# A hybrid decoder layer: the first four tiles put in another order, and three transposes of each later tile moved from TensorE to the DMA engines

### What is the reference?

```python
h = rmsnorm(x, pre_g)                              # x: (2048, 1024) on one core
u, v, ag, q, k, bv, bg, lr = split(h @ w_in)       # 1024,1024,1024, 512,512, 1024,1024, 16 columns
# branch A: gMLP gating, chunks of 128 tokens, 8 groups of 128 channels
a = gelu(u) * (tril(w_s) @ layernorm(gelu(v)) + b_s) * silu(ag)
# branch B: gated linear attention, 4 heads, dk 128, dv 256, chunks of 64 tokens
log_a = log_sigmoid(lr @ w_a2 + b_a2) / 16
b = cumsum(log_a)                                  # inside a chunk
o = tril((q*exp(b-ref)) @ (k*exp(ref-b)).T) @ bv + (q*exp(b)) @ S
S = exp(b_last) * S + (k*exp(b_last-b)).T @ bv
b_out = rmsnorm(o per head) * silu(bg)
y = x + rmsnorm(concat(a, b_out) @ w_out, post_g)
```

### What does the change do?

It has two parts.

First, the order of the first four tiles. The block v0 is loaded first of the large weights, POOL issues its first weight load only after x(0) has landed, and v0's products stand between the gates; v1's take the place where v0's stood among the scores. SP's list of loads is in another order: the small `bng` and `lng` go early, and w_s, ln_b, b_s, x(4), post_g, x(0) and x(1) for the sum, and x(5) stand behind a wait for the block v1 and for `s_Ek` reaching 4. `square_o` of the first four tiles writes its unused squares to `t2` and not to `bo`, and its wait on `s_boT` goes. In the `av`/`ag` stage ScalarE does `silu_a(t-1)` before `norm_v(t)`. A table of ScalarE is loaded at the start by an Exp on a constant.

Second, from tile 5 on `hT`, from tile 4 to 14 `boT`, and from tile 4 on `kd` are made by a DMA transpose from SBUF to SBUF, issued by SP: 11 + 11 + 12 DMAs. `take_hT` and `take_boT` then work in place in SBUF, `take_kd` goes. The transposes of tiles 0 to 4 (`hT`), 0 to 3 and 15 (`boT`) and 0 to 3 (`kdT`) stay on TensorE.

The weights' layout, the sizes and the arithmetic are the same otherwise.

```diff
-WBLOCKS = [("lr", C_LR, 16), ("q", C_Q, 512), ("k", C_K, 512), ("v0", C_V, 512), ("v1", C_V + 512, 512),
+WBLOCKS = [("lr", C_LR, 16), ("v0", C_V, 512), ("q", C_Q, 512), ("k", C_K, 512), ("v1", C_V + 512, 512),
@@ sp_program, the start
+        sy.dma_start(out=bng[:, :], in_=bn_g[:, :]).then_inc(ld_bng, 16)
+        sy.dma_start(out=lng[:, :], in_=ln_g[:, :]).then_inc(ld_lng, 16)
+
+        sy.wait_ge(ld_w["v1"], 16)
+        sy.wait_ge(s_Ek, G)
         sy.dma_start(out=flat(wTf), in_=w_s[:, :]).then_inc(ld_wT, 16)
         sy.dma_start(out=flat(lnbB), in_=ln_b.partition_broadcast(128)).then_inc(ld_lnb, 16)
         sy.dma_start(out=flat(Qsb), in_=b_s.partition_broadcast(128)).then_inc(ld_bs, 16)
+        load_xn(G)
@@ sp_program, the loop
+        for t in range(G, ntiles):
+            if t > G:
+                sy.wait_ge(s_bo, t)
+                sy.dma_start_transpose(out=boT_[t - 1], in_=bo[:, :]).then_inc(ld_boT, 16)
+            if t + 1 < ntiles:
+                sy.wait_ge(s_hb, t + 2)
+                sy.dma_start_transpose(out=hTs[(t + 1) % G][:, :, :], in_=hb[:, :]).then_inc(ld_hT, 16)
+            if t + 2 < ntiles:
+                load_xn(t + 2)
...
+            sy.wait_ge(s_kdT, t + 1)
+            sy.dma_start_transpose(out=kd[:, :].rearrange("p (h d) -> p h d", h=4), in_=flat(kdT)).then_inc(ld_kd, 16)
+            store(t - 1)
+            if t + 1 < ntiles:
+                load_xr(t + 1)
@@ pe_program: keys_and_scores, attend, output
-            pktb = claim("kdT", t)[:, :].bitcast(BF16)
             te.wait_ge(s_kdT, t + 1)
...
-            te.wait_ge(s_kd, t + 1)
+            if t < G:
+                te.wait_ge(s_kd, t + 1)
+            else:
+                te.wait_ge(ld_kd, 16 * (t - G + 1))
...
+            if t >= G:
+                te.wait_ge(s_bo, t + 1)
             te.wait_ge(s_ao, t + 1)
@@ pe_program, the loop
-            if t > G:
-                transposed_bo(t - 1)
             output(t - 1)
-            if more:
-                transposed_h(t + 1)
@@ act_program
-            if 0 < t < G:
-                se.wait_ge(s_boT, t)
...
             gelu_v(t)
+            silu_a(t - 1)
             norm_v(t)
-            silu_a(t - 1)
@@ dve_program: take_hT, take_boT
+                ve.wait_ge(ld_hT, 16 * (t - G))
+                ptb = hTs[t % G][:, :, :]
...
+                ve.wait_ge(ld_boT, 16 * (t - G + 1))
+                pbtb = boT_[t]
@@ pool_program
+        ge.wait_ge(ld_x[0], 16)
+        load_weights(("lr", "v0"))
+        root_x(0)
+        load_weights(("q",))
```

More of the change, by code:

```diff
@@ L173, in build_nc @@
     EX_ = [EX[:, min(t, G)] for t in range(ntiles)]
-    squares = (bo[:, :], vb[:, :], flat(boT), flat(aoT))
+    squares = (sgB[:, :], vb[:, :], flat(boT), flat(aoT))
     sq_ = [squares[t] if t < G else hb[:, :] for t in range(ntiles)]
+    hb_ = [bo if t in (1, 3) else hb for t in range(ntiles)]
     vn = bo
@@ L340, in keys_and_scores @@
         def keys_and_scores(t):
-            pktb = claim("kdT", t)[:, :].bitcast(BF16)
             te.wait_ge(s_kdT, t + 1)
-            for h in range(4):
-                ins = te.transpose(out=pktb[:, h * 128:(h + 1) * 128], in_=kdT[:, h, :], identity=identb[:, :])
-            ins.then_inc(done("kdT", t), 1)
+            if t < G:
+                pktb = claim("kdT", t)[:, :].bitcast(BF16)
+                for h in range(4):
+                    ins = te.transpose(out=pktb[:, h * 128:(h + 1) * 128], in_=kdT[:, h, :], identity=identb[:, :])
+                ins.then_inc(done("kdT", t), 1)
             psc = claim("sc", t)
@@ L419, in constant_part @@
             ins.then_inc(done("Q", i), 1)
-        te.wait_ge(s_cast, 2)
[L423 to L427, removed]
+        te.wait_ge(s_cast, 1)
+        te.wait_ge(s_zero, 2)
+        transposed_h(0)
+        low_rank(0)
+        transposed_h(1)
+        te.wait_ge(s_cast, 2)
+        gate(0)
+        low_rank(1)
+        transposed_h(2)
+        by_token("v0", 0)
+        gate(1)
+        low_rank(2)
+        by_token("v0", 1)
+        transposed_h(3)
+        gate(2)
+        low_rank(3)
+        by_token("v0", 2)
+        gate(3)
+        by_token("v0", 3)
         for t in range(G):
@@ L586, in square_y @@
             se.activation(out=t2[:, :], in_=po[:, :], func=AF.Square, accum_out=stat[:, 32:33]).then_inc(s_ssy, 1)
-        square_x(0)
-        square_x(1)
-        square_x(2)
         se.wait_ge(s_zero, 1)
+        se.activation(out=stat[:, 39:40], in_=mhalf[:, 0:1], func=AF.Exp)
+        for t in range(G):
+            square_x(t)
+        se.wait_ge(s_zero, 2)
         copy_lr(0)
         log_decay(0)
[L595 to L601, removed]
+        copy_lr(1)
+        log_decay(1)
+        copy_v(0, 0)
+        copy_lr(2)
+        log_decay(2)
+        copy_v(0, 1)
+        copy_lr(3)
+        log_decay(3)
+        copy_v(0, 2)
+        decays_q(0)
+        decays_k(0)
+        copy_v(0, 3)
         decays_q(1)
@@ L756, in dve_program @@
         ve.tensor_copy(out=identb[:, :], in_=cst[:, K_ID:K_ID + 128]).then_inc(s_cast, 1)
+        mean_x(0)
+        scale_x(0)
+        mean_x(1)
+        ve.wait_ge(ld_gt, 16)
+        take_hT(0)
+        scale_x(1)
+        mean_x(2)
         ve.wait_ge(ld_wa2, 16)
@@ L759, in dve_program @@
         ve.tensor_copy(out=wa2x[0:17, :], in_=vg[0:17, 0:512]).then_inc(s_cast, 1)
[L760 to L772 removed]
+        scale_x(2)
+        take_hT(1)
+        mean_x(3)
+        scale_x(3)
+        take_hT(2)
+        ve.wait_ge(s_zero, 4)
+        sum_decays(0)
+        take_hT(3)
+        for t in range(1, G):
+            sum_decays(t)
         take_q(0)
```

100 lines of the change are left out of this document (42 added, 58 removed).

### What does the profiler show before the change?

The page is one execution under the profiler, slowest core; times in us unless marked ns, Lnnn a source line. Parts: engine busy times, 40 slices in busy tenths (PEclk is TensorE's granted clock), DMA queues, the critical chain, the costliest instruction groups (busy, mean ns, idle before and its releaser), DMA issues.

```text
span 595.6 us, 13810 instructions; the slowest of 8 cores (593.4 to 595.6 us)
## 1 busy us (share of the span) xinstructions
PE 527.7 (89%) x5280; PEld 363.2 (61%) x5328; DVE 275.9 (46%) x580; ACT 281.0 (47%) x510; POOL 249.8 (42%) x269
## 2 busy tenths in 40 slices
PE   0439988889969989999999999999999999999974
PEld 0329545668634766858576767667584857676751
DVE  0535536543024355636464545555464646454450
ACT  2333244444603555464637364645636463745430
POOL 2297033244333454353525353444445352635331
PEclk9999999999979999999999999999999999999988
DMA  8999999592021311111120211111121211001000
GB/s 172 221 183 179 190 180 162 77 158 53 1 72 70 107 72 39 72 36 73 35 73 1 73 36 37 72 39 72 36 73 36 73 32 73 6 37 37 1 37 35
DMA packets 12626, 45.14 MB, mean 76 GB/s; under 512 B 1665, under 2 KB 1793, under 8 KB 12562
## 3 DMA queue, kind: packets, MB, share of 16 engines
q0 software_dynamic: 4464, 16.81, 18.0%
q1 hardware_dynamic: 8098, 27.44, 13.7%
HBM read 52.67 MB, written 8.39 MB: 103 GB/s over the span
## 4 chain that ended last, share of the span: by engine, by line
PE 79%; DVE 6%; issue 4%; POOL 4%; ACT 3%; DMA 2%; SPq 0%; DVEq 0%; ACTq 0%; POOLq 0%
PE pb L319 27%; PE pb L308 23%; PE po L407 19%; DMA vg<-b_a 2%; PE pb L330 1%; PE pb L298 1%; PE pb L392 1%; PE pb L361 1%; DVE bo L712 1%; PE po L378 1%; PE pb L384 1%; PE pb L337 1%; PE po L375 1%; PE pb L346 1%; ACT bo L572 1%
## 5 line engine op out<-in xcount | busy, mean ns | idle before, releaser
L884 POOL TENSOR_TENSOR uT<-uT,t 128x1024 f32<-128x1024 f32 x16 | 37.7, 2358 | 72.4 <-DVE t L742 69.7
L319 PE MATMUL pb<-hT,wi_ag 128*128 128x128 bf16 x1024 | 59.8, 219 | 3.5 <-ACT uT L558 3.5
L319 PEld LDWEIGHTS pb<-hT,wi_ag 128*128 128x128 bf16 x1024 | 58.3, 98 | 4.1 <-issue 3.8
L319 PE MATMUL pb<-hT,wi_au 128*128 128x128 bf16 x1024 | 59.8, 219 | 0.0
L319 PEld LDWEIGHTS pb<-hT,wi_au 128*128 128x128 bf16 x1024 | 57.8, 98 | 0.0
L308 PE MATMUL pb<-wi_av,hT 128*128 128x512 bf16 x253 | 57.2, 379 | 0.2
L308 PE MATMUL pb<-wi_v,hT 128*128 128x512 bf16 x241 | 55.0, 379 | 2.0 <-issue 1.7
L308 PE MATMUL pb<-wi_bg,hT 128*128 128x512 bf16 x241 | 54.9, 379 | 0.8
L407 PE MATMUL po<-wreg,aoT 128*128 128x512 bf16 x206 | 49.8, 386 | 2.6 <-POOL aoT L889 1.9
L898 POOL TENSOR_TENSOR xr<-xr,t 128x1024 f32<-128x1024 f32 x16 | 37.7, 2354 | 27.7 <-DVE t L752 27.7
L407 PE MATMUL po<-wreg,boT 128*128 128x512 bf16 x197 | 48.6, 379 | 0.6
(11 more groups left out here) (143 smaller groups left out, 911.5 us busy)
## 6 DMA issues: line engine op xcount, KB each, us to landing
xr<-x SPq DMA_DIRECT2D x16, 512.0 KB, 3.5
out<-xr SPq DMA_DIRECT2D x16, 512.0 KB, 2.6
xn<-x SPq DMA_DIRECT2D x12, 512.0 KB, 3.4
wreg<-w_out POOLq DMA_DIRECT2D x2, 2048.0 KB, 25.5
wreg<-x SPq DMA_DIRECT2D x4, 512.0 KB, 12.8
wi_v<-w_in POOLq DMA_DIRECT2D x2, 1024.0 KB, 22.6
wi_bg<-w_in POOLq DMA_DIRECT2D x2, 1024.0 KB, 24.9
wi_av<-w_in POOLq DMA_DIRECT2D x2, 1024.0 KB, 35.5
```

Source lines behind the costliest of these rows:

```text
L319: ins = te.matmul(pt[:, j * 128:(j + 1) * 128], lhsT=wi[what][:, c, j * 128:(j + 1) * 128], rhs=hT[:, c, :], start=(c == 0), stop=(c == 7))
L884: ge.tensor_tensor(out=uT[:, :, :], in0=uT[:, :, :], in1=t1, op=ALU.mult).then_inc(s_u1, 1)
```

### How fast was the old version?

| | |
|---|---|
| median of the runs | 598.26 us |
| the profiled execution, its own time | 597.02 us |
| its span on the slowest core, first to last instruction | 595.6 us |
| spans of the eight cores | 593.4 to 595.6 us |
| granted TensorE clock, mean of each core | 0.983 to 0.992 |
| busy share: TensorE, VectorE, ScalarE, GpSimd | 89%, 46%, 47%, 42% |
| DMA: share of 16 engines by the software queue (POOL), the hardware queue (SP) | 18.0%, 13.7% |

### What happened to the run time?

The kernel now needs 2.5% less time.

The median went from 598.04 us (597.12 to 598.54, 4 runs) to 582.90 us (581.58 to 583.93, 4 runs): ratio 0.9746, 95% interval 0.9722 to 0.977, so about 15.1 us faster where 15.7 were forecast. The profiled execution took 583.93 us against 597.02; its longest core spans 582.9 us.

The account below looks back on a forecast made before the run. TensorE's own list was taken to bound the later tiles, chains and loads the first 200 us. Front -2.2 and later tiles -13.4 took the profiled 597.02 to 581.4; adding 1.24 gave a 582.6 us median, range 576 to 589 (chance 0.54).

Parts of the forecast that it names:

- The transposes taken away: Later tiles: TensorE's chain loses 1.23 us in each of tiles 5 to 14, 13.4 us in all.
- L: Time from the source's end to a DMA transpose's landing: taken as 5 us for hT and boT, 4 for kd.
- The three dates: Later tiles: boT, hT and kd cause no wait if they land within 6.6, 7.2 and 6.4 us of their source.
- the rule of lateness, 2 x (L - 6.95): Later tiles: hT's and boT's delays add up, so beyond L = 6.95 us a tile loses twice the excess.
- the first rival: Later tiles: transposes land late at take_boT and take_hT, making the kernel slower, about 660 us at L = 10.5; chance 0.24.
- The front, x(4): Front: x(4), loaded behind SP's wait, lands at 79 us and holds attend(0), about 1 us later than before.
- the second rival: Front: x(4) lands at 65 us and attend(0) comes 13 us sooner, total 568 us; chance 0.11.
- The third rival: Later tiles gain but the front loses, with x(4) landing at 91 us, total 594 us; chance 0.08.
- the fourth: Later tiles don't shorten, as another engine takes over, total 595 to 598 us; chance 0.03.
- square_o: First tiles: without its wait on take_boT, 0.25 us is saved in each of three tiles, 0.7 in all.
- silu_a: av stage: put ahead of norm_v, it frees gelu_u sooner and removes TensorE waits of 2.63 and 0.88 us, saving 3.5.
- The clock after the long stand: Front: TensorE's 20 us stand ahead of attend(0) drops its clock to 1.2 GHz, costing perhaps 1 us.

Follow-up runs that it names:

- kd_on_pe: The kernel after, with kd transposed by TensorE again in every tile and its DMA dropped: 588.06 us, ratio 0.9812 to the kernel before.
- twice: The kernel after, with each DMA transpose of hT and boT done two times in a row, the second after the first landed: 587.14 us, ratio 0.982.
- Thrice: The kernel after, with each DMA transpose of hT and boT done three times in a row, each waiting for the one before: 668.82 us, ratio 1.1181.
- front_only: The new order of the first four tiles, with all transposes on TensorE as in the kernel before: 597.09 us, ratio 0.9969.
- x4_early: The kernel after, with the load of x(4) moved ahead of SP's waits for v1 and s_Ek: 572.85 us, ratio 0.9555.
- square_waits: The kernel after, with square_o waiting for take_boT of the previous tile again in the first four tiles: 585.32 us, ratio 0.9773.
- silu_back: The kernel after, with ScalarE doing norm_v(t) before silu_a(t-1) again: 587.51 us, ratio 0.9818.
- transposes_only: The old front of the kernel before, with the 34 DMA transposes: 587.38 us, ratio 0.9792.
- hT5_on_pe: The kernel after, with hT of tile 5 transposed on TensorE again, during tile 4: 582.37 us, ratio 0.9727.
- late_xr: x4_early_state_first, with SP issuing post_g, x(0) and x(1) for the sum and x(5) only after the last ag weight block landed: 568.13 us, ratio 0.9489.
- x4_early_state_first: x4_early, with tile 0's scaled state ahead of the w_s mask on GpSimd and VectorE waiting for b_s only in tile 1: 573.65 us, ratio 0.9565.

### Why the prediction held, and where it didn't

The transposes taken away: right. 1.23 us a tile by three rows of the chain; the steady tile went from 32.4 to 31.2, and kd_on_pe brings back the row that it should. The stretch from q(5) to q(15) gave 11.77 us where the rows in it make 11.85.

What replaces them: right in kind, long in size. I took L = 5 and 4 us; the issue-to-landing times are 3.1 and 2.4. Of my rows the side below, 2.3 us from the plain store and load, lay nearest; the anchor, the small load of 4.4 us, was too high. So were my 62 ns a packet as a bound: in the stretch of twice that holds both transposes of hb the DMA engines moved 2128 packets under 512 B, 1064 for each, and 3.1 x 16 / 1064 is 47 ns at most, with all that is fixed in it. (The 4.85 us from hT's landing to kdT are 4.81 by the rows; nothing hangs on it.) The three dates held. Thrice shows the rule of lateness, 2 x (L - 6.95), to 0.1 us in the waits of the tile shown, 5.2 for 5.1; twice has the loss begin where it should, but the tile shown loses 0.96 us instead of 0.5.

Two things are missing from that rule. One is the clock: behind waits of 3.09 and 2.10 us TensorE was at its lower level for part of the tile, 1.7 us in the one shown, and so the price of an L above 7 is larger than I gave it. The other is GpSimd. take_boT, which now reads SBUF and comes earlier, runs from 318.97 to 320.29 beside `decay_differences`, whose four instructions take 3.76 us there; they took 2.78 in before, take 2.77 in front_only, and 2.77 in twice and thrice, where take_boT starts after them. In twice it is the root beside take_boT that takes 1.52 us instead of 0.53. So about 1 us of GpSimd's time a tile goes with this VectorE instruction in SBUF, ahead of hb. In the kernel after it costs nothing that the chain shows, as hT lands long before it is due.

This also settles the first rival. The Trainium skill's price ("VectorE: DVE Perf Modes", § The three transpose paths) of 1309 ns for a block, taken eight times in turn, is 10.5 us by an estimate. The trace doesn't agree with that reading: the eight blocks of one DMA land in 3.1 us, so they don't cost one after the other.

The front, x(4): right. 79 forecast for the landing, 77.8 measured, and its steps held as well: the loads ahead of it landed at 59.4, 66.3 and 73.1 us, where 61, 67 and 73 were forecast. q at 33.9 (35 forecast), SP's wait over at 49.9 (51), attend(0) at 82.4 (83.6 to 84.2). That makes attend(0) 0.8 us sooner than before instead of 1 later, and x4_early shows that it was this load that hid the rest. Of the second rival's 14 us x4_early got 11.4, since b_s is late next. The third rival needed x(4) at 91 us; the fourth needed another engine to hold the steady tile at 32.4.

square_o: 0.3 us in each of the second and third rounds, forecast 0.25. The first lies in the slow stretch behind the stand: 8.0 us in the kernel after, 8.55 in square_waits. So it is about 0.9 to 1.1 us for all three where 0.7 was forecast. silu_a: forecast 3.5, 3.9 in the trace and 4.3 in the run that undoes it. The 0.4 is how a bracket counts, from the modelled end of the last matmul: from one start to the next the two waits of before cost 2.8 and 1.0 us. The clock behind the 2.63 us wait was not in the sum; on the core of the earlier trace rows it stayed up (3.73 us for 64 matmuls), on 2 other cores of before and 5 of silu_back it fell. The clock after the long stand: 5.19 - 3.62 = 1.6 us, forecast +1.

The term that is missing is tile 4. Its rows promised 1.23 us between q(4) and q(5), and it became 2.2 us longer. TensorE in both traces, before first (line 308 of before is line 328 of after):

```profile
210.35 0.38 PE L346 MATMUL pb<-identb,kdT 128*128 128x128 bf16 x4 [2.93 <-DVE kdT L685]
211.68 3.40 PE L308 MATMUL pb<-wi_bg,hT 128*128 128x512 bf16 x15
```

```profile
207.45 0.28 PE L371 MATMUL pb<-qeT,keT 128*64 128x128 bf16 x1 [3.47 <-DVE kdT L724]
208.82 5.95 PE L328 MATMUL pb<-wi_bg,hT 128*128 128x512 bf16 x16
```

The group takes 5.95 us instead of about 3.62; the granted clock is 0.65 from 208 to 216 us, where before has 1.00 from 210 to 218. In the chain that is +2.35 for the group and +0.6 for the scores and spatial products ahead of it, +0.54 of wait, and -1.27 of transposes: the 2.2 us that were found. It is not the length of the wait that decides. One profiled execution of each kernel has, over its eight cores:

| kernel | wait ahead of scores(4), us | cores of 8 on which the bg group takes longer than at the full clock |
|---|---|---|
| before | 2.9 | 2 |
| transposes_only | 3.5 | 5 |
| front_only | 3.0 | 7 |
| hT5_on_pe | 3.0 | 7 |
| x4_early | 3.5 | 7 |
| the kernel after | 3.5 | 8 |
| late_xr | 3.5 | 8 |

Each part of the change by itself goes with more falls than before had, the front with more of them. In front_only the slowest core loses 3.0 us in tile 4 with every transpose on TensorE. The long stand ahead of attend(0) is not the cause either, since late_xr has 1.2 us of it and falls on all eight cores. What in the front is, stays open. The last tile gave nothing of its 0.33: its output products take 8.56 us in the chain instead of 8.00.

Together the profiled execution is 2.5 us above the 581.4 of the sum. Behind that stand larger errors that offset each other: the stages from q(4) to the end gave 9.3 us instead of 13.4, those ahead of q(4) 3.4 instead of 2.2. The median is 0.3 us above the forecast, because it lies 1.0 us under its profiled execution, where I had put it 1.24 above, from the kernel before. So a part of the nearness is luck.

### What carries over to other kernels?

Where one engine's own list is the bound, write a date for each transfer that replaces work on it: source's end, reader's start less what comes in between, and which dates add up because one reader stands behind the other. Run the transfer twice and three times in a row to see how much room there is. A load in a queue behind a wait costs by its place: here the one line of x(4) was worth 11 us, nearly as much as all the transposes, and each bound so removed showed the next (b_s, then the ag weights), so that a move in a front that brings nothing by itself, as x4_early_state_first, may still be worth trying with the next. Price a stall with the clock that follows it, and look at more than one core, as the clock falls on some and not on others.

### What did the runs show of the hardware?

A transposing DMA of 128x1024 bf16 inside SBUF takes 3.1 us from issue to landing on the slowest core (3.0 to 3.9 over the eight), and one of 128x512 takes 2.4. Half the bytes save 0.7 us; a line through the two, an estimate, leaves 1.7 of the 3.1 us for what is fixed. SP is held 1.2 us by the issue of one, where a plain load holds it 0.5. In thrice, with three in a row, each waiting for the one before, each takes its full 3.1 us.

Some take longer. Of the 168 transposes of hb and bo that the kernel after issues from 200 us on, over its eight cores, 147 have no packet of the instruction queue (q8) in the first 3.0 us, and all of them land in 3.0 to 3.9 us. 21 have one, and 19 of these take 4.3 to 4.9. So the two go together; that the packet is the cause isn't shown by a run that moves it.

A VectorE instruction of 128x1024 bf16 from SBUF to SBUF (take_boT) went with about 1 us more for the GpSimd instructions beside it: 3.76 us instead of 2.77 for four differences of decays, 1.52 instead of 0.53 for a root. It took 1.32 us itself beside the former, where it took 1.22 from PSUM.

The clock: waits of 2.9 to 3.5 us were followed by the 1.2 GHz level on 2 of 8 cores in one kernel (before) and on 8 of 8 in another (silu_back), over the same group of products. A wait of 2.63 us in silu_back was followed by it on 5 of 8. After 1.22 us of waiting, in late_xr, the group was at full speed (3.62 us).
